# Delta scan: changing the layout of small matrices by transfers through DRAM instead of by products with an identity

**Profile.** How to read it: one execution, slowest core, us unless ns; L and a number is a source line. 1 busy time by engine, 2 the same in 40 slices (tenths; PEclk the granted TensorE clock), 3 DMA queues, 4 the chain that set the end, 5 groups by cost and what they waited for, 6 DMA issues and landing times.

```text
span 2243.5 us, 25806 instructions
## 1 busy us (share of the span) xinstructions
PE 2092.6 (93%) x10573; PEld 1149.1 (51%) x10573; DVE 908.9 (41%) x1512; ACT 486.4 (22%) x886; POOL 236.8 (11%) x173
## 2 busy tenths in 40 slices
PE   8999999999999999799999898989898978999998
PEld 5885554455676686444333333333332325865444
DVE  2447757873566554400110010101010104786954
ACT  2445645512222410100000000000000002332323
POOL 1420000302333021000000000000000004222000
PEclk9999999999999999899999999999999999999999
DMA  7220110022222344289999999999999996211111
GB/s 259 76 98 18 38 38 20 2 67 57 76 76 76 124 150 197 113 337 428 427 428 427 428 427 428 428 427 428 428 427 427 428 428 243 99 57 57 61 57 38
DMA packets 98857, 496.36 MB, mean 221 GB/s; under 512 B 10485, under 2 KB 37651, under 8 KB 73651
## 3 DMA queue, kind: packets, MB, share of 16 engines
q1 hardware_dynamic: 98739, 494.70, 54.8%
HBM read 491.21 MB, written 3.47 MB: 220 GB/s over the span
## 4 chain that ended last, share of the span: by engine, by line
PE 54%; DMA 19%; DVE 4%; ACT 1%; issue 1%; DVEq 0%; ACTq 0%
PE PS L2052 9%; DMA R<-w_up 8%; PE PS L2023 8%; DMA SL<-w_up 8%; PE PS L1189 6%; PE PS L1912 4%; PE PS L2755 4%; PE PS L2732 3%; PE PS L1997 2%; PE PS L1936 2%; DMA SL<-w_down 2%; DMA SL<-w_gate 2%; PE PS L3223 1%; PE PS L3217 1%; PE PS L2751 1%
## 5 line engine op out<-in xcount | busy, mean ns | idle before, releaser
L2023 PE MATMUL PS<-R 128*64 128x512 f32 x1024 | 230.4, 597 | 32.8 <-DMA R<-w_up 25.3
L2023 PE MATMUL PS<-SL,R 128*64 128x512 f32 x1024 | 227.6, 595 | 24.9 <-DMA SL<-w_gate 16.2
L2337 DVE TENSOR_TENSOR HT<-HT,PS 128x512 f32<-128x512 f32 x32 | 20.6, 684 | 368.0 <-PE PS L2023 368.0
L2023 PEld LDWEIGHTS PS<-SL,R 128*64 128x64 f32 x1024 | 72.5, 137 | 177.3 <-issue 127.0
L2023 PEld LDWEIGHTS PS<-R 128*64 128x64 f32 x1024 | 70.0, 137 | 181.8 <-issue 125.7
L2342 DVE COPY HT<-PS 64x512 f32<-64x512 f32 x16 | 10.9, 683 | 303.7 <-PE PS L2053 303.7
L2052 PE MATMUL PS<-SL,HT 128*64 128x512 f32 x256 | 114.4, 594 | 13.4 <-ACT HT L2167 6.2
L2052 PE MATMUL PS<-R,HT 128*64 128x512 f32 x256 | 114.3, 594 | 12.7 <-ACT HT L2167 7.0
L859 PE MATMUL PS<-HT,SL 128*128 128x512 f32 x256 | 115.0, 603 | 0.8 <-PEq L282 0.8
L2053 PE MATMUL PS<-SL,HT 128*64 128x512 f32 x256 | 114.9, 596 | 0.0
L2053 PE MATMUL PS<-R,HT 128*64 128x512 f32 x256 | 114.8, 595 | 0.0
(11 more groups left out here) (493 smaller groups left out, 3578.0 us busy)
## 6 DMA issues: line engine op xcount, KB each, us to landing
R<-w_gate SPq DMA_DIRECT2D x32, 2048.0 KB, 35.4
SL<-w_gate SPq DMA_DIRECT2D x32, 2048.0 KB, 33.9
SL<-w_up SPq DMA_DIRECT2D x32, 2048.0 KB, 32.8
R<-w_up SPq DMA_DIRECT2D x32, 2048.0 KB, 32.8
SL<-w_down SPq DMA_DIRECT2D x31, 2048.0 KB, 35.4
R<-w_down SPq DMA_DIRECT2D x28, 2048.0 KB, 28.5
SL<-w_in SPq DMA_DIRECT2D x18, 2048.0 KB, 7.9
SL<-grow SPq DMA_DIRECT2D x32, 256.0 KB, 3.7
```

What stands on the lines that cost most here:

```text
L2023: m = pe.matmul(banks[n][half * CAP:(half + 1) * CAP, :], XC[x // 2 % 2][:, 2 * j + k, toks], w[:, k, (2 * half + n) * 512:(2 * half + n + ...
```

**Starting point.**

| What | us |
|---|---|
| time, median of 3 runs | 2245.78 |
| profiled execution, its own time | 2245.28 |
| profiled execution, span in the trace | 2243.5 |
| TensorE busy in the span | 2092.6 (93%) |
| VectorE busy in the span | 908.9 (41%) |
| TensorE busy in 469.60 to 521.40 (pieces 1 to 7, VectorE's substitution beside them) | 51.80 of 51.80 |
| TensorE busy in 531.60 to 551.10 (step 0) | 17.24 of 19.50 |
| TensorE busy in 689.00 to 716.00 (step 6 begins at 696.66) | 26.18 of 27.00 |
| VectorE busy in 689.00 to 716.00 | 15.69 of 27.00 |

**Computes.**

```python
k_beta = k * beta[..., None]
a_mat = jnp.where(strict, jnp.einsum('bhnid,bhnjd->bhnij', k_beta, k) * decay, 0.0)
t_mat = a_mat + jnp.eye(GDN_CHUNK, dtype=jnp.float32)
sol = lax.linalg.triangular_solve(t_mat, rhs, left_side=True, lower=True, unit_diagonal=True)
u, w = sol[..., :dv], sol[..., dv:]
...
def step(state, inp):
    qk_c, qd_c, kd_c, u_c, w_c, gl_c = inp
    v_new = u_c - jnp.einsum('bhcd,bhde->bhce', w_c, state)
    o_c = (jnp.einsum('bhcd,bhde->bhce', qd_c, state)
           + jnp.einsum('bhij,bhje->bhie', qk_c, v_new))
    state = state * gl_c[..., None, None] + jnp.einsum('bhcd,bhce->bhde', kd_c, v_new)
    return state, o_c
```

**Patch.** The Grams of each head are stored to a DRAM tensor `kk32` and loaded back with a matrix on each partition (`KT`); the inverses `Y` are stored to `yrow` and loaded back into `X32` by four transfers. The products of `by_matrix` and `by_token` are gone, and so are the copies of GpSimd that fed the first and the evictions that followed both. Fillers 8 and 9 run right after piece 7, before step 0. The remaining 14 are shared out anew: step 0 has one in its middle instead of one at its end, and steps 5 and 6 have one (in the middle) instead of two.

```diff
-        KKb = SL[2][:, 2048:4096]
-        KKbv = KKb.rearrange("p (c d h j) -> p c d h j", c=NT, d=2, h=HEADS)
+        KT = SL[2][:, 2048:4096]
+        kk32 = nc.dram_tensor("kk32", [64, 2048], F32, kind="Internal").ap()
+        yrow = nc.dram_tensor("yrow", [P, 2048], F32, kind="Internal").ap()
...
-                def for_both(i):
-
-                    pool.wait_ge(inv["kd"], i + 1)
-                    if i == 0:
-                        pool.wait_ge(p3_done, 8)
-                    g(gp.tensor_copy(KKbv[:, :, :, i, :], KKd[:, :, i, :].unsqueeze(2).to_broadcast([P, NT, 2, 32])), inv["both"])
...
             @block.sync
...
-                sp.wait_ge(inv["cols"], 2)
-                sp.dma_start(grow, trow).then_inc(inv["rows"], 16)
+
+                def matrix_rows(i):
+
+                    sp.wait_ge(inv["kd"], i + 1)
+                    to = kk32.rearrange("(r c h) (j b i) -> r h b j c i", r=2, c=NT, j=32, b=2)
+                    for r in range(2):
+                        for b in range(2):
+                            sp.dma_start(to[r, i, b], KKd[Q32[2 * r + b], :, i, :]).then_inc(inv["kk"], 16)
+                    if i == 0:
+                        sp.wait_ge(p3_done, 8)
+                    sp.wait_ge(inv["kk"], 64 * (i + 1))
+                    for d in range(2):
+                        sp.dma_start(KT[8 * d + i:P:16, :], kk32[i:64:8, :]).then_inc(inv["kt"], 16)
+
+                for i in range(HEADS):
+                    matrix_rows(i)
+                    if i == 3:
+                        sp.wait_ge(inv["cols"], 2)
+                        sp.dma_start(grow, trow).then_inc(inv["rows"], 16)
...
-        SHARE = (1, 2, 2, 2, 2, 2, 2, 2, 1)
-        EX0 = [KD + sum(SHARE[:n]) for n in range(10)]
+        SHARE = (1, 2, 2, 2, 2, 1, 1, 2, 1)
+        EX0 = [KD + 2 + sum(SHARE[:n]) for n in range(10)]
 
         def extra(n, i):
 
-            if n == 0:
-                i -= 1
             m = EX0[n] + i
             return m if EX0[n] <= m < EX0[n + 1] else None
...
+                def inverses():
+
+                    sp.wait_ge(E4["y_out"], 16)
+                    sp.wait_ge(E4["ex_done"], KD - 1)
+                    by_token = yrow.rearrange("(r m) (b i c) -> r b i m c", r=2, b=2, i=32)
+                    for r in range(2):
+                        for b in range(2):
+                            sp.dma_start(X32[Q32[2 * r + b], :, :], by_token[r, b]).then_inc(E4["x32"], 16)
 
                 sp.wait_ge(inv["rows"], 16)
                 load_piece(2)
                 rows(0)
                 for m in range(3, KD + 2):
+                    if m == KD:
+                        sp.wait_ge(E4["y_ready"], 1)
+                        sp.dma_start(yrow, Y).then_inc(E4["y_out"], 16)
                     load_piece(m)
+                inverses()
                 rows(1)
+                for m in range(KD, KD + 2):
+                    load_piece(m + 2)
...
-                by_matrix()
                 for m in range(1, KD):
                     attended(m)
                     if m == 4:
                         gram_k(0)
                         gram_q(0)
-                by_token()
+                for m in range(KD, KD + 2):
+                    filler(m)
...
-                for k in (0, 2):
-                    act.wait_ge(E4["bk_done"], k + 1)
-                    a(cp(X32[:, :, 8 * k:8 * k + 8].rearrange("p m c -> p c m"), PS[BK_BANKS[k]][:, :].rearrange("p (c m) -> p c m", c=8), ACT.Copy),
-                      E4["x32a"])
+                filled(KD)
                 diagonal(0)
+                filled(KD + 1)
...
                 dve.wait_ge(inv["fac"], 1)
-                for k in range(4):
-                    dve.wait_ge(E4["kt_done"], k + 1)
-                    v(tt(EL[:, 512 * k:512 * k + 512], PS[KT_BANKS[k]][:, :], EL[:, 512 * k:512 * k + 512], ALU.mult), E4["lt_ready"])
+                dve.wait_ge(inv["kt"], 32 * HEADS)
+                v(tt(EL, KT, EL, ALU.mult), E4["lt_ready"])
...
                 exponents(0)
                 products(0)
-                for k in (1, 3):
-                    dve.wait_ge(E4["bk_done"], k + 1)
-                    v(nc.vector.tensor_copy(X32[:, :, 8 * k:8 * k + 8].rearrange("p m c -> p c m"),
-                                            PS[BK_BANKS[k]][:, :].rearrange("p (c m) -> p c m", c=8)), E4["x32d"])
+                filled(KD)
                 diagonal(0)
+                filled(KD + 1)
```

More of the change, by code:

```diff
@@ L752, in build @@
         pre = {n: sem("p_" + n) for n in ("u_ready", "sp_ready", "g_ready", "cum_done", "G_ready", "pre_ready")}
-        inv = {n: sem("w_" + n) for n in ("gram", "kd", "src", "cols", "diff", "exp", "fac", "both", "rows")}
+        inv = {n: sem("w_" + n) for n in ("gram", "kd", "src", "cols", "diff", "exp", "fac", "rows", "kk", "kt")}
         NC3 = 3 * HEADS
@@ L814, in _ @@
                 g(gp.tensor_scalar(EL, EL, 0.0, None, ALU.min), inv["diff"])
-                def for_both(i):
-                    pool.wait_ge(inv["kd"], i + 1)
-                    if i == 0:
-                        pool.wait_ge(p3_done, 8)
-                    g(gp.tensor_copy(KKbv[:, :, :, i, :], KKd[:, :, i, :].unsqueeze(2).to_broadcast([P, NT, 2, 32])), inv["both"])
-                for i in range(5):
-                    for_both(i)
                 pool.wait_ge(inv["exp"], 1)
@@ L827, in _ @@
                 g(gp.tensor_tensor(Lv, Lv, by_j(2), ALU.mult), inv["fac"])
-                for i in range(5, HEADS):
-                    for_both(i)
             @block.sync
@@ L1061, in build @@
         ogT = OG.rearrange("p (h s) -> p h s", h=HEADS)
-        names = ("zero", "kt_done", "lt_ready", "y_ready", "bk_done", "x32a", "x32d", "xd_act", "xd_dve", "xop", "x64",
+        names = ("zero", "lt_ready", "y_ready", "y_out", "x32", "xd_act", "xd_dve", "xop", "x64",
                  "gk_done", "gq_done", "row_read", "diff_ready", "qe_ready", "dec_ready", "ba_ready", "qd_ready", "AT_ready", "qk_ready",
@@ L1129, in fresh @@
             return PAIRS[n][0] == 0
-        KT_BANKS, BK_BANKS = (1, 2, 5, 6), (4, 7, 0, 3)
+        X32_IN = 16 * 4
         spent.extend([p3_done, conv_done, silu_done, sq3, ss3, rstd3, qk_norm, tr3, tr3_evac, *pre.values(),
-                      *[inv[n] for n in ("gram", "kd", "src", "cols", "diff", "exp")]])
+                      *[inv[n] for n in ("gram", "kd", "src", "cols", "diff", "exp", "kk")]])
         with nc.Block() as block:
@@ L1153, in rows @@
                         if n == 1:
-                            sp.wait_ge(E4["bk_done"], 4)
+                            sp.wait_ge(E4["y_out"], 16)
                         elif n:
@@ L1162, in rows @@
                         else:
-                            sp.wait_ge(E4["kt_done"], 4)
+                            sp.wait_ge(E4["lt_ready"], 1)
                         src = grow[64 + mats(c, d, heads):68 + mats(c, d, heads), :]
                         sp.dma_start(flat(B["BR"]), src.rearrange("(o h) t -> o (h t)", o=1).to_broadcast([P, 512])).then_inc(brow_in[d], 16)
+                def inverses():
+                    sp.wait_ge(E4["y_out"], 16)
+                    sp.wait_ge(E4["ex_done"], KD - 1)
[3 more added lines that the diff above has]
+                            sp.dma_start(X32[Q32[2 * r + b], :, :], by_token[r, b]).then_inc(E4["x32"], 16)
                 sp.wait_ge(inv["rows"], 16)
@@ L1197, in more, with filler @@
                     m = extra(n, i)
[L1198 to L1202, removed]
+                    if m is not None:
+                        filler(m)
+                def filler(m):
+                    if m > KD:
                         pe.wait_ge(E4["ex_out"], m)
@@ L1205, in more @@
                     project(m, PS[4])
[L1207 to L1228, removed]
                 def gram_k(n):
@@ L1233, in gram_k @@
                             pe.wait_ge(E4["AT_ready"], q - 1)
-                        else:
-                            pe.wait_ge(E4["lt_ready"], 4)
                         for i, h in enumerate(heads):
@@ L1253, in level_P @@
                     if n == 0:
-                        pe.wait_ge(E4["x32a"], 2)
-                        pe.wait_ge(E4["x32d"], 2)
+                        pe.wait_ge(E4["x32"], X32_IN)
+                        pe.wait_ge(E4["ex_out"], KD)
                     for i in range(4):
@@ L1406, in more, with filled @@
                         return
+                    filled(m)
+                def filled(m):
                     kind, j = EXTRA[m]
@@ L1427, in diagonal @@
                             if n == 0:
-                                act.wait_ge(E4["x32d"], 2)
+                                act.wait_ge(E4["x32"], X32_IN)
                                 act.wait_ge(E4["zero"], 1)
@@ L1496, in halves @@
                     if n == 0:
-                        pool.wait_ge(E4["x32a"], 2)
-                        pool.wait_ge(E4["x32d"], 2)
```

(7 more changed lines are left out.)

**Estimate beforehand.** TensorE was taken to bound the stretch before the steps, then to finish each step together with VectorE's chain. Step ends summed to -1.6 us against 6 to 12 us of clock loss: 2252 us, 2243 to 2261 in 8 of 10 cases.

**Effect.** New time over old: 1.004, so close to no change.

The changed kernel takes 2255.0 us (median of 9 runs, 2250.73 to 2258.28) against 2246.69 us before (9 runs, 2243.03 to 2249.29): a ratio of 1.004, 95% interval 1.0031 to 1.0049. It is slower by about 8 us. The profiled execution took 2250.73 us, with a span of 2248.8 us, and lies at the fast end of its nine.

What follows compares the result with a forecast made beforehand.

Steps and rivals of the forecast that it cites:

- The start of the steps: Before step 0: steps start near 529.7 instead of 531.6, 2 us gained, with 1.6 us between the two moved fillers.
- The return of the inverses: Before step 0: loading the matrices back needs 9 to 11 us from 514.6 and should hide behind the moved fillers.
- The free fillers: Ends of steps 5 and 6: the fillers taken away were nearly free, so each step shortens by under 1 us.
- The clock: After step 0's end and gaps in steps 5 and 6: idling costs 2 to 4 us each, together 6 to 12.
- The term that was mis-sized: step 0: Step 0: its filler moves forward into the chain; the last transpose, at 549.4 before, comes about as late, near 550.
- a way to the other side: Whole kernel: clock holds, DMA returns early, freed steps run ahead, about 2240 us; faster by over 0.2% given 0.1.

**Why the prediction was right.**

The forecast was 2252 us, slower than before, in a range of 2243 to 2261; the kernel took 2255.0 us against 2246.69 us before. The direction and the mechanism hold; how near the total came is in part luck, since one term was too small and another too large. **The main cause: the change took two sets of layout products off TensorE, but two fillers of 7.03 us each took up nearly all of the time that they left, and these had cost almost nothing at the ends of steps 5 and 6; and the filler of step 0 went from the end of its step, beside VectorE's work, to its middle, where TensorE's list sets the pace.** With the transfers kept and all fillers put back where they were, the kernel took 2242.97 us, 4 us less than before; the move of the fillers therefore costs 12 us and turns a gain into a loss. Of the 11.2 us between these two traces 3.8 us lie ahead of step 0, 4.3 us in step 0, and 1.5 and 3.0 us in steps 1 and 6, which ran at a lower clock; the other differences nearly cancel.

- **The start of the steps.** The prediction said that the steps start 2 us earlier, since the moved fillers fill the freed time, with 1.6 us between them. The stretch from the end of piece 0 to step 0 fell from 73.1 to 71.6 us, and the gap between the fillers was 1.59 us.
- **The return of the inverses.** It was put at 9 to 11 us, hidden behind the fillers. The loads were issued from 512.31, and VectorE's wait for them ended at 521.79, 9.5 us later, while TensorE ran fillers until 527.3. So they were hidden. The number is not shown to be more than luck: the row that the prediction starts from, 1,024 packets in 2.2 us, gives 17.6 us for 8,192 when it is scaled, and how 9 to 11 us come from it is not said. With the fillers put back TensorE waited 11.73 us for the inverses, and the kernel was still faster than before.
- **The free fillers.** The prediction read from one row that the filler at the end of step 5 is nearly free: the next step waited 0.82 us for VectorE's transpose in spite of it. Without that filler step 5 fell from 30.5 to 29.4 us only, though 7.03 us of TensorE work were gone. With 5.3 us of useless products, whose results nobody reads, in the place of the lost filler it took 29.5 us. The next step waits for VectorE's transposes, and these end at about the same time with a filler beside them or not. TensorE's busy time does not show this: before, it was 29.7 us of the 30.5 us of the step.
- **The clock.** It was put at 6 to 12 us for three gaps, and the runs show less. After the gaps of 5.74, 2.61 and 2.49 us the granted clock was 0.94 in step 1, 0.83 in step 6 and 0.92 in step 7, where it had been 1.00, and these steps were 1.3, 3.0 and 1.1 us longer than before, 5.4 us together. With six useless products in each of the gaps, steps 1 and 6 ran at 1.00 and were 1.5 and 1.9 us shorter, and the kernel took 2250.34 us: faster with more work. So some 3.4 us are the clock's, by one trace of each kernel. Step 7 is not settled: it took 40.4 us there at 0.92, and 40.6 us at 0.96 in the kernel with the lone fillers at the ends of their steps. Four gaps of over 3 us were expected within and behind steps 5 and 6; they were 2.18, 2.61, 3.78 and 2.49 us. "TensorE: Matmul & The Clock Gate" in the Trainium skill (Part 1, on the HAM clock gate) says that the clock has two levels, 1.2 and 2.4 GHz, and that idling takes it to the lower one. The trace agrees: after a wait of 2.45 us in step 0 of the changed kernel 16 products of 128x128x128 took 3.48 us at a granted clock of 0.56, and the same products took 2.05 us at 1.00 in the kernel with the lone fillers at the ends, where the wait was 1.45 us.
- **The term that was mis-sized: step 0.** The prediction let its last transpose come near 550, about as late as before. Counted from the same point of the program it came 3.5 us later (549.42 before, 550.12 after in a trace that runs 2.83 us ahead), and 3 us later than forecast. Before the change, step 0 did not even end with that transpose: the filler at its end ran on to 551.2, and step 1 came behind it. The step takes 23.3 us instead of 19.5, with one filler in both, and although the clock in it was 0.85 and not 0.78. In the middle of the step the filler lies on the chain, VectorE's part of its eviction comes before the next evictions of the step, and TensorE idles 2.45 us there, so that the clock falls within the step too. The clock's term, 6 to 12 us where the steps behind the gaps grew by 5.4 us and some 3.4 us of that are the clock's, made up for this; that is the luck in the total.
- **What the prediction did not see.** It called the taken fillers free and did not ask about the ones that stay. In the middle of a step TensorE's own list is the chain, and a filler there adds nearly its whole length. With the lone fillers of steps 0, 5 and 6 moved from the middle to the end the kernel took 2229.0 us, 0.9913 of before: step 0 fell from 23.3 to 15.8 us, step 5 from 29.4 to 22.7 and step 6 from 32.6 to 23.8. Part of this is the clock, which was 1.00 in these three steps then. Against the kernel with useless products in the gaps, in which steps 5 and 6 ran at 1.00 too, they are 6.8 and 6.9 us shorter, where the filler is 7.03 us long. The prediction named a way to the other side, about 2240 us, by a clock that holds, an early return of the data and freed steps that run ahead. In the kernel that took 2229.0 us the clock did hold from step 0 to step 6, but step 0 started no earlier than in the changed kernel, and what made the steps run ahead was another place for three fillers.

What stays open is the clock's share in the 8 us: the useless products gave back 1.4 us by the traces and 4.7 us by the medians. Open is also why step 7 takes 1 to 2 us more in each kernel with moved fillers. That the products of the layout cost what their rows say was not tried by itself.

**What to carry to other kernels.**

Work that fills a wait is worth what the wait is worth at that place: before moving it, look in the trace which engine's row ends the wait behind it. Where the next product waits for another engine even with the filler there, the filler is nearly free, and taking it away gains next to nothing and may cost clock; where TensorE's own list is the chain, the same filler costs nearly its full length. When fewer fillers are left than places, take them out of the chain first.

**What the runs showed of the hardware.**

In step 0 a long wait cost the clock no more than a short one. After 11.73 us of idling step 0 ran at a granted clock of 0.81 and took 19.0 us; after 2.92 us, in the kernel before, at 0.78 and 19.5 us; and with no wait ahead of it, and the same order of work inside, at 1.00 and 15.8 us. So the fallen clock costs this step 3 to 4 us.

Issuing four like transfers one after the other took SyncE much longer than issuing one. The four loads of `yrow` have 2,048 runs of 128 bytes each; the first took 0.51 us to issue and the next three 2.77, 1.26 and 1.48 us, 6.14 us from the start of the first to the end of the last. The store of the same 1 MB in runs of 8 KB took 0.58 us to issue. As the four are alike, the number of their runs alone does not set the time; what held up the last three was not tried. "DMA: Bandwidth & Descriptors" in the Trainium skill (Issuing engines are not separate DMA queues) says that the time to initiate a DMA is usually small relative to the DMA itself; here it is 6.14 of the 9.5 us until the data was used, and the measurement decides.
